# Feed-forward hidden layer: all 24 panel pairs of the later chunks by seven quarter products, instead of 12

## The diff under test

The pairs at j = 2, 3 and 6, 7 of chunks 1 to 3 of both layers go through `pair()` as well, so that all eight `wf1` panels of such a chunk are four pairs on end. The order of the weights, the order of the products and the rule of the splitting are kept.

```diff
-PAIR_FIRST = {("wf1", 32 * layer + 8 * c + j): f"ff{layer}" for layer in range(2) for c in (1, 2, 3) for j in (0, 4)}
+PAIR_FIRST = {("wf1", 32 * layer + 8 * c + j): f"ff{layer}" for layer in range(2) for c in (1, 2, 3) for j in (0, 2, 4, 6)}
 PAIR_FIRST.update({("wg2", j): "gu2" for j in range(8, 22, 2)})
 PRODUCTS = ("11", "12", "S1", "S2", "22", "S4", "S3")
```

## What the kernel has to compute

```python
D_MODEL, D_FF = 1024, 4096
def _sq_relu_mlp(h, w1, w2):
    return jnp.square(jax.nn.relu(h @ w1)) @ w2
...
h = _layer_norm(DEEPNORM_ALPHA * h + _sq_relu_mlp(h, ffn_w1[layer], ffn_w2[layer]),
                ln_g[layer, 1], ln_b[layer, 1])
```

## The kernel as it stood

| | |
|---|---|
| median of 3 runs | 2706.78 us |
| span of the profiled execution | 2704.5 us |
| TensorE (PE) busy | 2652.7 us, 98% |
| VectorE (DVE) busy | 1448.8 us, 54% |
| ScalarE (ACT) busy | 1080.8 us, 40% |
| chain that ended last, plain matmuls (L683) | 70% |
| the same, matmuls of `pair()` (L725) | 7% |
| DMA, share of 16 engines | 25.9% |
| granted TensorE clock | 9 tenths in the 40 slices, save 8 in the last |

### Profiler output for the unedited kernel

One profiled execution on the slowest core, in us unless ns is written; L12 is line 12 of the kernel. 1 busy time (PEld: TensorE's weight loads), 2 busy tenths in 40 slices (PEclk: granted clock), 3 DMA queues, 4 the chain that ended last, 5 costly groups with the idle time before them and its releaser, 6 DMA issues.

```text
span 2704.5 us, 39939 instructions
## 1 busy us (share of the span) xinstructions
PE 2652.7 (98%) x16572; PEld 2343.7 (87%) x16572; DVE 1448.8 (54%) x2445; ACT 1080.8 (40%) x1743; POOL 279.4 (10%) x350
## 2 busy tenths in 40 slices
PE   8999999999999999999999999999999999999997
PEld 7888999999988888888888988888888897988887
DVE  5664665545543434576546543435666664645554
ACT  4655443323433233353234422323566543533333
POOL 1000300001200000210000300002211130300002
PEclk9999999999999999999999999999999999999998
DMA  4111223223111212222234232222322222222321
GB/s 143 55 48 48 79 94 127 86 79 126 55 63 63 97 62 85 86 86 94 76 104 141 85 113 97 86 94 71 110 86 71 70 87 79 66 98 82 106 88 61
DMA packets 67685, 232.98 MB, mean 86 GB/s; under 512 B 9008, under 2 KB 11440, under 8 KB 67120
## 3 DMA queue, kind: packets, MB, share of 16 engines
q1 hardware_dynamic: 67504, 230.41, 25.9%
HBM read 228.25 MB, written 2.10 MB: 85 GB/s over the span
## 4 chain that ended last, share of the span: by engine, by line
PE 88%; DVE 4%; ACT 3%; POOL 2%; issue 2%; DMA 1%; SPq 0%; DVEq 0%; POOLq 0%; ACTq 0%
PE ps L683 70%; PE ps L725 7%; PE ps L1030 2%; POOL R L3075 1%; PE ps L1161 1%; PE ps L733 1%; PE ps L925 1%; PE ps L885 1%; PE ps L1016 1%; POOL S L3060 1%; ACT HT L1450 1%; DVE R L2211 1%; DVE HT L2204 1%; DVE LENT L2162 1%; PE ps L1237 1%
## 5 line engine op out<-in xcount | busy, mean ns | idle before, releaser
L683 PE MATMUL ps<-XH,WH 128*128 128x264 f32 (+2 forms) x1552 | 470.5, 341 | 10.1 <-DVE XL L3034 7.6
L683 PE MATMUL ps<-XL,WH 128*128 128x264 f32 (+2 forms) x1552 | 457.1, 332 | 0.0
L683 PE MATMUL ps<-XH,WL 128*128 128x264 f32 (+2 forms) x1552 | 456.1, 332 | 0.0
L683 PE MATMUL ps<-HH,LENT 128*128 128x264 f32 (+2 forms) x2000 | 444.3, 318 | 3.0 <-DVE LENT L2162 1.9
L683 PE MATMUL ps<-XH,LENT 128*128 128x264 f32 (+2 forms) x1808 | 436.8, 332 | 5.0 <-DVE XL L2228 4.8
L2162 DVE TENSOR_TENSOR WL<-RAW,WH 128x1024 fp32r<-128x1024 f32 (+2 forms) x260 | 316.0, 1218 | 222.3 <-ACT WH L1406 221.0
L1406 ACT ACTIVATE WH<-RAW 128x1024 fp32r<-128x1024 f32 (+2 forms) x260 | 267.9, 1034 | 228.3 <-PE ps L683 187.6
L683 PEld LDWEIGHTS ps<-HH,LENT 128*128 128x128 f32 x2000 | 324.3, 189 | 31.6 <-DVE LENT L2162 2.3
L683 PEld LDWEIGHTS ps<-XH,LENT 128*128 128x128 f32 x1808 | 302.1, 189 | 42.5 <-DVE XL L2228 5.6
L2162 DVE TENSOR_TENSOR LENT<-RAW,LENT 128x1024 fp32r<-128x1024 f32 (+2 forms) x202 | 245.2, 1222 | 140.4 <-ACT LENT L1406 139.9
L683 PEld LDWEIGHTS ps<-XH,WH 128*128 128x128 f32 x1552 | 270.5, 190 | 50.0 <-issue 18.2
(11 more groups left out here) (256 smaller groups left out, 3395.4 us busy)
## 6 DMA issues: line engine op xcount, KB each, us to landing
RAW<-in_wf SPq DMA_DIRECT2D x128, 512.0 KB, 3.3
RAW<-in_wr SPq DMA_DIRECT2D x48, 512.0 KB, 3.3
RAW<-in_wg SPq DMA_DIRECT2D x44, 512.0 KB, 3.3
RAW<-in_wu SPq DMA_DIRECT2D x44, 512.0 KB, 3.3
RAW<-in_wd SPq DMA_DIRECT2D x32, 512.0 KB, 3.3
RAW<-in_we SPq DMA_DIRECT2D x24, 512.0 KB, 3.4
RAW<-in_wm SPq DMA_DIRECT2D x24, 512.0 KB, 3.2
RAW<-in_wro SPq DMA_DIRECT2D x16, 512.0 KB, 3.2
```

Source lines behind the costliest of these rows:

```text
L683: mm = e.matmul(o[:, to:to + m], wt, xt[:, k, c0 + a * m:c0 + (a + 1) * m], start=(n == 0 and j == 0), stop=(n == nk - 1 and j == 2))
```

## Measured

Change in run time: +2.3%.

The changed kernel takes 2770.23 us (median of 4 runs, 2764.59 to 2773.6) against 2706.23 us before: a ratio of 1.0234, 95% interval 1.0222 to 1.0246. It is 64 us slower, where 36 were forecast.

The account below looks back on a forecast made before the run. The prediction took TensorE to bound the kernel where the change acts: 54 us of waits against 16 us saved made it 38 us slower, less a little for overlapping tails, giving 2742 us, 8 times in 10 between 2722 and 2758.

Parts of the forecast that it names:

- The saving: Feed-forward chunks of both layers: twelve more pairs take about 16 us of TensorE work away, all on the path.
- The place and length of the wait: At product S1 of each pair following a pair, TensorE waits for `S13`: 3.2, 2.9, 2.9 us per chunk, 54 us in all.
- The 2.9 for the later pairs: Third and fourth pairs of a chunk: estimated lateness of `S13` at S1, about 2.9 us each.
- the two terms given for it: Third and fourth pairs: no split in the predecessor's tail, 1.2 us less, but two units behind it instead of one.
- what a wait costs TensorE: Products behind each wait: no slowdown counted; six chunks lose 54 us of waits, against 16 saved, 38 us slower.
- The strongest way to the other side: Both engines run ahead, `S13` ready before each pair: only the saving left, about 2691 us; faster by over 0.2% had chance 0.08.

## Afterwards

### Why the prediction was right in its direction and wrong in its size

**The main cause.** With all eight `wf1` panels of a chunk computed as four pairs on end, each pair that follows a pair makes TensorE wait, and the waits slow it down afterwards. Each pair needs six splitting units and its predecessor offers four turns, so the unit `S13` (two sums of weights, split into high and low parts), which the third product S1 reads, is split behind the predecessor's whole tail. In the trace of the changed kernel TensorE waits 18 times for 2.64 us, 47.5 us in all, once in every pair that follows a pair. Behind 15 of these waits its granted clock is 0.69 to 0.83 in the next five products (9.16 us in place of 7.54 in the first of them). Against that stands a saving of 16 us.

**The saving: right.** The prediction took 16 us of TensorE work off, by 10.2 us for a pair against 11.72 us for two plain panels in the first layer, and 10.01 against 11.11 in the second. A pair without a pair ahead of it still takes 10.22 and 10.03 us in the changed kernel.

**The place and length of the wait: right, a little long.** The prediction read it out of the order of the units and of the time at which a unit behind a pair's tail was ready in the kernel before. It gave 3.2, 2.9 and 2.9 us in a chunk, 54 us in all; measured were 2.5 to 2.7 us, 47.5 in all. The first was long because a unit in that place was ready 6.1 us behind the pair's end in the kernel before, and 5.4 us in the changed one: before, VectorE came to the pair's last eviction 0.73 us behind that end, after, 0.02 us, and the way from there to ScalarE's rounding took 3.04 us in both. The 2.9 for the later pairs was a guess: the two terms given for it, a split less in the tail and a unit more behind it, are of about the same size (1.2 us each).

Three runs show that the order of the units is the cause. With 12 pairs as before, but put side by side two by two, the kernel took 2729.22 us, with just six such waits. With the sums of weights cut from 512 to 8 columns, but the order kept, it still took 2766.86 us, with all 18 waits unchanged. With a turn to split behind each of the seven products, and the work left whole, no wait for a split was left in a pair. VectorE's load by itself explains none of the three.

**The step that failed: what a wait costs TensorE.** The prediction's sum was 54 less 16, as if TensorE went on behind each wait at full speed; it put the cost behind a wait at nothing, without a reason. In the changed kernel three matmuls behind a wait take 0.66 us where three later ones take 0.37, at 1.2 and at 2.4 GHz. With 20 unneeded matmuls put into each wait, so that TensorE stayed at work while `S13` was as late as before, the kernel took 2751.23 us, 19.0 less, with the mean granted clock back from 0.983 to the 0.992 of the kernel before. The five products behind the waits of the changed kernel give some 24 us for the clock: 17 such stretches of 60 matmuls add up to 152 us, and at some 7.5 each they would take 127.5. The run with the unneeded matmuls shows less, in part because there the clock fell behind two other waits, for 3.0 us.

Two smaller terms were left out too. Behind a stop the 60 matmuls take 7.54 us even at full clock, and 5/7 of 10.2 is 7.29: 0.25 us each time, at most 4.5 us for 18 of them. And TensorE waits twice more, 2.46 and 2.47 us, ahead of the first plain `wf2` panel in the last chunk of each layer, where the kernel before has no such wait: 4.9 us. Then 47.5 + 24 + 4.5 + 4.9 - 16 = 65 us, where 64 were measured; with 19 for the clock it is 60.

The Trainium skill, in "TensorE: Matmul & The Clock Gate", section "HAM oscillation — how this bites in real kernels", describes a kernel in which a wait in every tile lets TensorE's clock fall, so that the next tile starts at the lower level each time. The traces here agree in kind: a wait in each pair that follows a pair, and a granted clock of 0.69 to 0.83 behind 15 of the 18. The waits it describes are for DMA and longer (it puts them at about 3 to 5 us); here they were 2.5 to 2.7 us long, and not all had a low clock behind them: in the kernel with pairs side by side, with equal waits, one chunk had a clock of 1.00 behind it and the next 0.81.

**The strongest way to the other side: the lead alone would not have been enough.** The prediction said that if VectorE and ScalarE ran far enough ahead for `S13` to be ready, the time would be about 2691 us. With a turn behind each of the seven products the waits for the splits did go, but the kernel took 2736.47 us: VectorE is busy 10.90 us in a stretch of 12.20, about the length of a pair there, and TensorE waits 22.0 us in all for evictions by ScalarE instead. Only with the sums of weights cut to 8 columns in addition did it fall to 2712.73 us. So there was a second limit close behind the first: four pairs on end ask more of VectorE and ScalarE, in their fixed order, than the 10.2 us of a pair give.

### What to carry to other kernels

A scheme that takes a share of the matmuls away at the price of preparatory work in other engines could hide that work here as long as cheap tiles lay between the dear ones, and not when the dear ones stood on end. Before such a pattern is made dense, count the turns at which preparation may happen against the units that a tile needs, and see which product reads the last unit. Price a wait of TensorE of 2 to 3 us at more than its length: here 47.5 us of waits cost 19 to 24 us more in clock. Even useless matmuls put into the waits gave 19 us back; whether needed work moved there would give more was not tried.

### What the runs showed of the hardware that was not expected

- A wait of 2.5 to 2.7 us can bring TensorE down from 2.4 to 1.2 GHz for the first matmuls behind it, at a loss of about 1.6 us, in three cases 2.7 to 2.8; the same wait does not always do so. In the changed kernel 15 of 18 such waits had a granted clock of 0.69 to 0.83 behind them; in the kernel with pairs side by side it was four of six, and the other two had 1.00.
- With product 22 moved ahead of S1, so that TensorE came to S1 later, the first two waits of each chunk shrank (to 1.06 and 1.22 us in the first chunk), and the granted clock stayed at 1.00 behind all twelve of them; behind the third, 2.30 us in the first chunk, it was 0.77 or 0.78 in five chunks of six.
- Work whose result nobody reads counts as work for the clock: with 20 matmuls into a bank that is cleared afterwards the granted clock stayed at 1.00 behind the waits so filled.
